# Attention scores of a hybrid encoder layer issued two units at a time, with PSUM banks chosen one by one

## The edit

In the steady loop the units 0 and 1, 2 and 3, 4 and 5 are issued back to back. The odd one of each pair goes into a second PSUM tile, ps_t, which is made of two of the five banks of the other products. The second pair stands behind out(t-1), the third in the middle of za, unit 6 after half of zb. The banks of all other products are named one by one instead of by turn. ScalarE, VectorE and GpSimd follow the new order; on VectorE the second half of the merge stands behind the normalisation of mixer A's first half. Work and data are the same.

```diff
+    def in_pairs(t): return 7 <= t < LAST
+    SECOND = (1, 3, 5)
+    def s_bank(t, u): return ps_t if in_pairs(t) and u in SECOND else ps_s
...
+            def two_scores(t, u):
+                assert (u + 1) in SECOND
+                before = banks.take_two(3, ((a_e, nsc(t, u + 1)),))
+                for w_ in before:
+                    for s_, n_ in w_[:-1]:
+                        pe.wait_ge(s_, n_)
+                scores(t, u)
+                scores(t, u + 1, [w_[-1] for w_ in before])
+                banks.two_ended(3)
...
             for t in range(7, LAST):          # TensorE
                 n = t + 1
-                scores(t, 0)
-                inproj(n, "qa", 0, 4)
-                q_k_there(t, 1)
+                banks.choose(0, 2, 1, 3, 4, 2, 1, 0, 1, 0, 2, 1, 3, 4, 0, 2, 3, 4, 0, 2, 1)
+                two_scores(t, 0)
+                inproj(n, "qa", 0, 8)
                 ob(t - 1)
-                pv(t, "A", 0, [0])
-                scores(t, 1)
-                inproj(n, "qa", 4, 8)
+                pv(t, "A", 0, [0, 1])
                 inproj(n, "a")
-                q_k_there(t, 2)
-                inproj(n, "qb", 0, 2)
-                scores(t, 2)
-                inproj(n, "qb", 2, 6)
-                pv(t, "A", 0, [1])
-                inproj(n, "qb", 6, 8)
-                scores(t, 3)
+                inproj(n, "qb")
                 inproj(n, "k", 0, 4)
                 pv(t, "A", 1, [0, 1])
                 inproj(n, "k", 4, 8)
+                q_k_there(t, 2)
                 out(t - 1)
-                pv(t, "B", 0, [2, 3])
-                scores(t, 4)
+                two_scores(t, 2)
                 inproj(n, "v")
-                pv(t, "B", 0, [4])
-                scores(t, 5)
-                inproj(n, "za")
+                inproj(n, "za", 0, 4)
+                two_scores(t, 4)
+                inproj(n, "za", 4, 8)
+                pv(t, "B", 0, [2])
                 q_k_there(t, 6)
-                inproj(n, "zb", 0, 2)
+                inproj(n, "zb", 0, 4)
                 scores(t, 6)
-                inproj(n, "zb", 2, 4)
-                pv(t, "B", 0, [5])
+                pv(t, "B", 0, [3, 4])
                 inproj(n, "zb", 4, 8)
                 inproj(n, "g0", 0, 4)
-                pv(t, "B", 0, [6])
+                pv(t, "B", 0, [5])
                 inproj(n, "g0", 4, 6)
                 pg(t - 1)
+                pv(t, "B", 0, [6])
                 ple(t - 1)
+                inproj(n, "g0", 6, 8)
                 pv(t, "B", 1, [2, 3, 4, 5, 6])
-                inproj(n, "g0", 6, 8)
...
             for t in range(7, LAST):          # ScalarE
-                if t > 7:
-                    xs(n)
                 e(t, 1)
+                xs(n)
                 sq(n, "qa"); sq(n, "a")
-                if t > 7:
-                    e(t, 2)
                 va_out(n)
-                sq(n, "qb")
-                e(t, 3)
-                sq(n, "k")
+                sq(n, "qb"); sq(n, "k")
+                e(t, 2); e(t, 3)
+                h_cast(t - 1)
+                h_sum(t - 1)
                 e(t, 4)
-                h_cast(t - 1); h_sum(t - 1)
-                e(t, 5)
                 v_out(n)
                 ka_out(n)
+                e(t, 5)
+                tz(n, 0)
                 e(t, 6)
-                tz(n, 0); tz(n, 1)
+                tz(n, 1)
...
             for t in range(7, LAST):          # VectorE
                 em(t, 0)
+                em(t, 1)
                 gob(t - 1, 0); merge(t - 1, 0)
-                gob(t - 1, 1); merge(t - 1, 1)
-                if t > 7:
-                    xs(n)
-                em(t, 1)
-                ss(n, "qa"); ss(n, "a")
-                if t > 7:
-                    on(t, 0)
+                xs(n)
+                gob(t - 1, 1)
+                ss(n, "qa")
+                on(t, 0)
+                merge(t - 1, 1)
+                ss(n, "a")
+                norm(n, "qa")
                 ss(n, "qb")
-                norm(n, "qa")
                 on(t, 1)
```

More of the change, by code:

```diff
@@ L45, in __init__, with take_two, two_ended, choose @@
     def __init__(self, n):
-        self.order, self.let_go, self.bank = list(range(n)), [()] * n, {}
+        self.order, self.let_go, self.bank, self.chosen = list(range(n)), [()] * n, {}, []
     def take(self, key, let_go):
-        i = self.order.pop(0)
+        i = self.chosen.pop(0) if self.chosen else self.order[0]
+        self.order.remove(i)
         before, self.let_go[i], self.bank[key] = self.let_go[i], let_go, i
         return i, before
+    def take_two(self, i, let_go):
+        before = [self.let_go[j] for j in (i, i + 1)]
+        for j in (i, i + 1):
+            self.order.remove(j)
+            self.let_go[j] = let_go
+        return before
+    def two_ended(self, i):
+        self.order += [i, i + 1]
+    def choose(self, *which):
+        self.chosen += which
     def ended(self, key):
@@ L144, in build @@
     xcon = sb("xcon", [128, 3], F32)
-    ps_mm = [pst(f"psmm{i}", [128, 512], F32) for i in range(5)]
+    ps_t = pst("pst0", [128, 1024], F32)
+    ps_mm = [pst(f"psmm{i}", [128, 512], F32) for i in range(3)] + [ps_t[:, 0:512], ps_t[:, 512:1024]]
     ps_s = pst("pss0", [128, 1024], F32)
@@ L296, in _ @@
                      "k": lambda t: [(d_kf, nkv_out(t))] if kv_out(t) else [(d_kn, nkv(t))],
-                     "a": lambda t: [(a_va, na(t)), (d_af, t - LAST + 1) if t >= LAST else (d_an, na(t))],
+                     "a": lambda t: [(d_af, t - LAST + 1) if t >= LAST else (d_an, na(t))],
                      "qa": lambda t: [(d_qan, nq(t))], "qb": lambda t: [(d_qbn, nq(t))],
@@ L396, in q_k_there, with scores @@
                     pe.wait_ge(a_kb, nkv(t))
-            def scores(t, u):
+            def scores(t, u, free=None):
+                ps = s_bank(t, u)
+                if free is None:
+                    last = nsc(t, u) - (2 if in_pairs(t) and u - 1 in SECOND else 1)
+                    free = [(a_e, last), None] if last else [None, None]
                 vt = vt_of(t)
@@ L405, in scores @@
                     if u < 2:
-                        i = pe.matmul(ps_s[:, hh * 512:(hh + 1) * 512], kaT[rows, slot_a(kt), :], qaT[par][rows, :],
+                        i = pe.matmul(ps[:, hh * 512:(hh + 1) * 512], kaT[rows, slot_a(kt), :], qaT[par][rows, :],
                                       start=True, stop=True)
-                        if hh == 0 and nsc(t, u) > 1:
-                            i._wait_ge(a_e, nsc(t, u) - 1)
+                        if free[hh]:
+                            i._wait_ge(*free[hh])
                 if u >= 2:
@@ L414, in scores @@
                             rows = slice(hh * 64, (hh + 1) * 64)
-                            i = pe.matmul(ps_s[:, hh * 512 + hq * 128:hh * 512 + (hq + 1) * 128],
+                            i = pe.matmul(ps[:, hh * 512 + hq * 128:hh * 512 + (hq + 1) * 128],
                                           kbT[rows, slot_b(kt), cs], qbT[par][rows, cs], start=True, stop=True)
-                            if hq == 0 and hh == 0:
-                                i._wait_ge(a_e, nsc(t, u) - 1)
+                            if hq == 0 and free[hh]:
+                                i._wait_ge(*free[hh])
                 i.then_inc(m_sc, 1)
+            def two_scores(t, u):
[7 more added lines that the diff above has]
+                banks.two_ended(3)
             def pv(t, mixer, hh, us):
@@ L683, in _ @@
             z_tr(6, ("th", 5, 1), mbuf, 1, (d_hc, 2))
+            banks.choose(1, 3, 4, 0, 2, 3, 4, 0, 2, 1)
             inproj(7, "g0", 0, 4)
@@ L738, in _ @@
                     q_k_there(n, 0)
+                    q_k_there(n, 1)
                     pe.wait_ge(p_xT, t - 5)
@@ L1044, in e @@
                 else:
-                    act.activation(out=E[:], in_=ps_s[:], func=AF.Exp)._wait_ge(m_sc, g).then_inc(a_e, 1)
+                    act.activation(out=E[:], in_=s_bank(t, u), func=AF.Exp)._wait_ge(m_sc, g).then_inc(a_e, 1)
             def tz(t, half):
@@ L1212, in _ @@
                 e(t, 0)
-                if t > 7:
-                    xs(n)
                 e(t, 1)
-                if t == 7:
-                    e(t, 2)
-                    xs(n)
+                xs(n)
                 sq(n, "qa"); sq(n, "a")
-                if t > 7:
-                    e(t, 2)
                 va_out(n)
-                sq(n, "qb")
-                e(t, 3)
-                sq(n, "k")
+                sq(n, "qb"); sq(n, "k")
+                e(t, 2); e(t, 3)
+                h_cast(t - 1)
+                h_sum(t - 1)
                 e(t, 4)
-                h_cast(t - 1); h_sum(t - 1)
-                e(t, 5)
                 v_out(n)
                 ka_out(n)
+                e(t, 5)
+                tz(n, 0)
                 e(t, 6)
-                tz(n, 0); tz(n, 1)
+                tz(n, 1)
                 kb_out(n)
@@ L1949, in _ @@
```

(2 more changed lines are left out.)

## The computation

```python
def project(h, g_in, w_in, ...):
    u = rms_norm(h, g_in) @ w_in            # 1024 -> 5376 columns: qa, ka, va, za, qb, kb, vb, zb, ga, gb
    ...                                     # q and k: RMSNorm per head of 64

def band_attention(q, k, v, bias, valid, sink):
    s = einsum('bnqhgd,bnkhd->bnhgqk', qg, k) * dh ** -0.5 + bias
    pr = softmax(s)                         # mixer A with a sink; A: 2 chunks back, B: 8 chunks back
    return einsum('bnhgqk,bnkhd->bnqhgd', pr, v)

def merge_and_finish(h, oa, ob, za, zb, ga, gb, p, ...):
    branch_a = (oa * silu(za)) @ w_o_win
    branch_b = (ob * silu(zb)) @ w_o_band
    h = h + (sigmoid(ga) * branch_a + sigmoid(gb) * branch_b) @ w_out
    gate = sigmoid(rms_norm(h, g_ple) @ w_ple_gate)
    return h + gate * (p @ w_ple)
```

## Where the time went without the edit

| | before |
|---|---|
| median of 3 runs | 1203.69 us |
| profiled execution, its own time | 1201.66 us |
| span of its slowest core | 1200.1 us |
| granted TensorE clock (mean by core) | 0.996 to 1.000 |
| PE busy | 1156.6 us (96%) |
| DVE, ACT, POOL busy | 729.0, 635.3, 473.7 us |
| PE share of the chain that ended last | 88% |

### One profiled run, no edit

How to read it: one execution, slowest core, us unless ns; L and a number is a source line. 1 busy time by engine, 2 the same in 40 slices (tenths; PEclk the granted TensorE clock), 3 DMA queues, 4 the chain that set the end, 5 groups by cost and what they waited for, 6 DMA issues and landing times.

```text
span 1200.1 us, 24081 instructions; the slowest of 8 cores (1192.0 to 1200.1 us)
## 1 busy us (share of the span) xinstructions
PE 1156.6 (96%) x8216; PEld 563.2 (47%) x8216; DVE 729.0 (61%) x1492; ACT 635.3 (53%) x982; POOL 473.7 (39%) x518
## 2 busy tenths in 40 slices
PE   4989999999999999999999999999999999999977
PEld 2444444444444444444444444444444444444433
DVE  3665645665666556666665556666655567666655
ACT  3675445555545555555545555555555555554542
POOL 4643214433443334434443344344433444444350
PEclk9999999999999999999999999999999999999999
DMA  9999253333433333234333333333333333343391
GB/s 189 199 178 170 51 110 77 67 62 82 87 76 81 83 79 79 60 70 87 80 78 82 83 75 70 64 83 84 77 80 87 75 66 83 99 88 95 97 137 58
DMA packets 177894, 108.82 MB, mean 91 GB/s; under 512 B 155824, under 2 KB 161072, under 8 KB 175696
## 3 DMA queue, kind: packets, MB, share of 16 engines
q1 hardware_dynamic: 159520, 73.17, 25.2%
q0 software_dynamic: 18256, 34.12, 17.7%
HBM read 80.83 MB, written 21.50 MB: 85 GB/s over the span
## 4 chain that ended last, share of the span: by engine, by line
PE 88%; DVE 3%; DMA 3%; POOL 2%; issue 2%; ACT 1%; SPq 1%; ACTq 0%; DVEq 0%; POOLq 0%
PE psmm L323 48%; PE psmm L468 26%; PE pso L447 4%; PE pss L415 4%; PE psmm L485 2%; PE pss L406 2%; POOL st L1825 1%; DMA W_in<-w_in 1%; SPq L2019 1%; DMA y<-xb 1%; DMA xb<-xm 0%; PE psmm L907 0%; ACT ET L1045 0%; DMA actT<-zs 0%; DVE xb L1480 0%
## 5 line engine op out<-in xcount | busy, mean ns | idle before, releaser
L323 PE MATMUL psmm<-W_in,xT 128*128 128x512 bf16 (+1 forms) x2776 | 639.4, 370 | 2.2 <-DVE qkn L1356 0.9
L323 PEld LDWEIGHTS psmm<-W_in,xT 128*128 128x128 bf16 x2776 | 243.1, 98 | 244.8 <-issue 14.6
L1045 ACT ACTIVATE ET<-pss 128x1024 bf16<-128x1024 f32 x213 | 217.4, 1021 | 154.5 <-PE pss L415 130.5
L1825 POOL TENSOR_TENSOR st<-st,mhalf 128x8 f32<-128x8 f32 (+1 forms) x137 | 192.5, 1411 | 41.7 <-DVE st L1335 38.8
L1063 ACT ACTIVATE tg<-psmm,st 128x512 bf16<-128x512 f32 x128 | 88.1, 688 | 188.3 <-PE psmm L323 188.3
L1836 POOL TENSOR_TENSOR zs<-ont,zs 128x256 bf16<-128x256 f32 x126 | 84.1, 668 | 193.2 <-DVE ont L1431 193.1
L1405 DVE TENSOR_TENSOR ET<-ET,tabAs 128x1024 bf16<-128x1024 bf16 x64 | 44.1, 689 | 130.2 <-ACT ET L1045 130.2
L468 PE MATMUL psmm<-W_out,actT 128*128 128x512 bf16 x512 | 116.4, 379 | 2.9 <-DVE qkn L1356 2.7
L468 PE MATMUL psmm<-W_pg,actT 128*128 128x512 bf16 x512 | 116.1, 379 | 1.0 <-DVE actT L1510 0.5
L1493 DVE SCALAR_TENSOR_TENSOR psmm<-t1t,psmm 128x512 f32<-128x512 f32 x64 | 41.6, 692 | 99.8 <-PE psmm L485 99.8
L988 ACT ACTIVATE scr<-psmm 128x512 f32<-128x512 f32 (+1 forms) x137 | 70.9, 518 | 51.7 <-PE psmm L323 51.2
(11 more groups left out here) (211 smaller groups left out, 1352.9 us busy)
## 6 DMA issues: line engine op xcount, KB each, us to landing
y<-xb SPq DMA_DIRECT2D x32, 512.0 KB, 2.9
xb<-xm SPq DMA_DIRECT2D x29, 512.0 KB, 3.7
W_in<-w_in POOLq DMA_DIRECT2D x9, 1024.0 KB, 32.7
xT<-xmT POOLq DMA_DIRECT2D x28, 256.0 KB, 3.9
W_out<-xh POOLq DMA_DIRECT2D x4, 512.0 KB, 9.4
pT<-pmT POOLq DMA_DIRECT2D x32, 64.0 KB, 2.5
W_out<-w_out POOLq DMA_DIRECT2D x2, 1024.0 KB, 40.1
W_pg<-w_pg POOLq DMA_DIRECT2D x2, 1024.0 KB, 31.5
```

The lines of the kernel that those rows point to most:

```text
L323: i = pe.matmul(bank[:, 0:w], xa[:, c * 128:(c + 1) * 128], W_in[ri][:, c, :], start=(c == 0), stop=(c == 7))
L1045: act.activation(out=E[:], in_=ps_s[:], func=AF.Exp)._wait_ge(m_sc, g).then_inc(a_e, 1)
L1825: pool.tensor_tensor(out=st[:, o + 26 + c:o + 26 + c + nh], in0=st[:, o + c:o + c + nh], in1=mhalf[:, 0:nh], op=ALU.pow)._wait_ge(rdy, n_( ...
```

## A guess before measuring

TensorE was taken to bound the kernel, busy for the whole 34.02 us turn of the steady loop. 1203.7 - 17.6 for fewer switches + 1.4 for waits = 1187.5 us; predicted 1187 us, range 1180 to 1203.

## Measured

Run time went up by 1.0%.

| | before | after |
|---|---|---|
| median, 4 runs each | 1203.6 us | 1215.11 us |
| profiled execution, its own time | 1201.66 us | 1212.88 us |
| span of its slowest core | 1200.1 us | 1211.3 us |
| granted TensorE clock (mean by core) | 0.996 to 1.000 | 0.995 to 0.998 |
| PE busy | 1156.6 us (96%) | 1144.2 us (94%) |

The change made the kernel slower: the ratio to before is 1.0103, 95% interval 1.0077 to 1.013. One run of before, of 1405.12 us, and three of a kernel further down (the one with 256 waits) were taken in the slower state that some executions show, and no comparison uses them.

A forecast was written before the change was run, and what follows sets the result against it.

The forecast's parts named there:

- The saving: TensorE's steady loop: seven score-unit groups become four, three switches fewer, about 0.63 us a turn, 17.6 us in 28 turns.
- the allowance of 0.05 us a turn: Steady loop: waits the new order may open, since all fits closely; 0.05 us a turn, 1.4 us.
- the strongest way to the other side: Each turn, out or the second score pair waits 1 us for VectorE's longer chain; 1214 us; no separate chance given.
- the merge's second half: VectorE: it leaves later while out starts about 1 us sooner; out's transposed input needs 2.5 us, a few tenths to spare.
- the banks of a and qb: Score units 2 and 3 need these banks; named as a close fit, with no size of its own.
- the 1.3 us between pv's halves of mixer B: pv of mixer B's second half follows its first by six matmuls, 1.3 us, instead of 22; a close fit.

The follow-up runs named there:

- the one with 256 waits: The changed kernel with 256 already satisfied TensorE waits put ahead of its first transpose; its profiled execution took 1235.2 us.
- 192 instructions: The kernel before, in its own order, with 192 satisfied TensorE waits put ahead of its first transpose; 1215.94 us, ratio 1.0115.

## Looking back

### Why the prediction was wrong

The prediction was 1187 us with a range of 1180 to 1203; the kernel took 1215.11 us, 1.0% more than before instead of 1.4% less.

**The saving came.** The prediction had it that a score unit (a group of 64-row matmuls) on its own wastes 0.20 to 0.22 us where TensorE goes from full matmuls to 64-row ones and back, and that three switches fewer save 0.63 us a turn, 17.6 us in 28 turns. A turn without a hole takes 33.47 us instead of 34.11: 0.64 us. In turns 8 to 30 that is 14.8 us; turns 31 to 34 gave 1.6 us more (137.1 to 135.5) once nothing held them. The Trainium skill, "TensorEngine Tiling (Array Packing)", section "Key Properties", says that changing the tiling mode drains TensorE; the trace agrees, at about 0.1 us a switch.

**The step that failed is the allowance of 0.05 us a turn for waits that the order may open**, 1.4 us in all. Holes took 30.4 us in its place, and none of the large ones is the one that was named as the strongest way to the other side (out or the second pair of score units waiting for VectorE in each turn).

- The main cause of the measured slowdown: in most turns a fetch of TensorE's own instructions, one 16 KB packet on one of 16 DMA engines, meets the DMA transpose of zs. Fifteen of its sixteen completion steps come as ever; the last is late, the transpose lands about 4.2 us after issue instead of 2.4, and ow, which needs it after 3.47, waits. With nothing but 200 idle TensorE instructions ahead of the program, which move the fetches, turns 8 to 30 took 772.4 us instead of 789.1; with 256, a whole fetch, they took 789.5 us. With 224 the hole was in nearly all turns up to 20 and, on the profiled core, in none after. So the fetch costs 16.7 us in turns 8 to 30. In turns 31 to 34 it costs 3.0 us (138.5 with VectorE's copy of v put first, 135.5 with ow behind g2 as well): 19.7 us, more than the saving of 16.4. With ow one piece later the transposes still landed after 4.5 us, and the kernel took 1194.6 us against 1207.8.
- Turns 8 to 30 lose 2.6 us more to small waits that stay when the fetches are out of the way (772.4 against 23 x 33.47 = 769.8) (on the profiled core 0.8 us for VectorE and 0.4 us for the input of a dense product can be read as waits).
- Turn 7 lost 5.0 us (36.1 to 41.1): the change dropped this turn's own order, and the first normalisation of mixer A came to stand behind tile 8's load. The diff shows it, and the prediction priced all 28 turns alike. With VectorE's part of that order put back, turn 7 still took 40.2 us: the next wait on the same load, for a bank that the new list of banks gives to out, took its place.
- Turns 31 to 34 lost 3.1 us to the bank of v, which the new list gives to g0 while VectorE copies v for the output. With the copy ahead, the four turns took 138.5 us instead of 141.6.

The sum of the parts, means of the cores: -14.8 - 1.6 for the pairs in turns 8 to 34, +19.7 fetch, +2.6 small waits, +3.1 bank of v, +5.0 turn 7, -0.8 for start and rest make +13.2 us, from 1196.1 to 1209.3; the medians of the slowest cores differ by 11.5 us.

**What was feared to be close:** the merge's second half, the banks of a and qb, and the 1.3 us between pv's halves of mixer B. From 214 to 1064 us TensorE waited once, 0.3 us, for the input of a dense product that the merge feeds; behind that it waited once for the bank of qb, 1.1 us, in turn 34, where VectorE also copies a for the output.

**What could have been seen.** The margin of the transpose was in the trace of before: it landed 2.4 us after issue and was needed after 3.34. The prediction looked at margins only where the order of work changed, and this one had grown by 0.13 us. That a fetch comes about twice a turn can be read from the page, as q8 with 69 packets; which of them meets what depends on the count of instructions, and nothing in the diff speaks of it.

**Open.** Where exactly a fetch starts was not foreseen well: the moves by 224 and by 192 instructions came out 3 us too short and 2 us too long. That the late step is the step of the engine with the fetch is inferred from the times, and why it comes about 1 us after the fetch packet has ended was not looked into; nor was the rest of turn 7's wait taken away.

### What to carry to other kernels

Grouping the half-height matmuls pays what the trace says, here about 0.2 us for each group fewer, if nothing else waits. A DMA that a tight loop relies on needs slack for one instruction fetch on one of its engines, here 1.5 to 2.1 us beyond its usual landing. In these two kernels, whose turns are 512 and 511 TensorE instructions, two fetches of 256, the fetches fell at nearly the same places in each turn: clear of the transpose in every turn before, on it in 22 of 28 after. So a mere reordering turned a clean loop into one with a hole, and it is worth looking at where the fetches fall. When a loop has exceptional turns at either end, price them apart, and look at each handing over of a fixed bank there.

### What the runs showed of the hardware

- TensorE's instructions arrive over the DMA engines that carry the data, 16 KB for about 256 instructions, 0.9 to 2.4 us for a packet. Of 103 packets that came 1.7 to 2.17 us after the issue of a 128 x 512 transpose, 102 held its landing back from 2.4 to 3.9 us or more, mostly 3.9 to 4.5; of 16 at 2.18 to 2.32 us one did, of 10 at 2.33 to 2.51 us nine, and of 26 at 3.3 to 4.0 us none.
- A satisfied semaphore wait costs TensorE about 0.11 us in its queue: 256 of them ran from 5.1 to 32.9 us. The loop started only 20.7 us later for them.
